# Two decoder-style blocks on one core: block 1's norm-to-feature steps rearranged, and the FFN up product fed a 512-wide operand

**Trace summary.** The page is one execution under the profiler, slowest core; times in us unless marked ns, Lnnn a source line. Parts: engine busy times, 40 slices in busy tenths (PEclk is TensorE's granted clock), DMA queues, the critical chain, the costliest instruction groups (busy, mean ns, idle before and its releaser), DMA issues. The chain is left out here.

```text
span 1828.8 us, 24810 instructions
## 1 busy us (share of the span) xinstructions
PE 1669.9 (91%) x9673; PEld 1390.6 (76%) x9673; DVE 1060.8 (58%) x1777; ACT 808.6 (44%) x1382; POOL 258.8 (14%) x319
## 2 busy tenths in 40 slices
PE   7988999989889999889789989999999796989996
PEld 6666999876668998777557678888787594679985
DVE  5685676456856785544665654444432747567754
ACT  6454555354545554432144543333212632465543
POOL 2000013600020116100000001111531000001171
PEclk9999999999999999999899999999999898989998
DMA  7455665545569555532065433333223251146651
GB/s 241 150 187 161 184 183 174 193 148 161 175 179 255 157 162 174 171 98 70 23 207 162 146 108 92 92 93 110 74 97 110 93 155 47 49 122 183 187 180 54
DMA packets 265978, 256.36 MB, mean 140 GB/s; under 512 B 8777, under 2 KB 208717, under 8 KB 265606
## 3 DMA queue, kind: packets, MB, share of 16 engines
q1 hardware_dynamic: 262582, 244.85, 43.8%
q0 software_dynamic: 3104, 9.85, 1.6%
q10 hardware_dynamic: 176, 0.07, 0.0%
HBM read 253.64 MB, written 1.10 MB: 139 GB/s over the span
## 5 line engine op out<-in xcount | busy, mean ns | idle before, releaser
L1122 DVE TENSOR_TENSOR wL<-ring,wH 128x1024 fp32r<-128x1024 f32 (+2 forms) x364 | 453.5, 1251 | 327.8 <-ACT wH L1622 324.7
L1622 ACT ACTIVATE wH<-ring 128x1024 fp32r<-128x1024 f32 (+2 forms) x364 | 376.4, 1040 | 327.7 <-PE psv L547 314.9
L547 PE MATMUL psv<-hH,wH 128*128 128x256 f32 (+1 forms) x1504 | 473.7, 315 | 18.6 <-issue 14.3
L547 PE MATMUL psv<-hL,wH 128*128 128x256 f32 (+1 forms) x1504 | 471.6, 314 | 0.0
L547 PE MATMUL psv<-hH,wL 128*128 128x256 f32 (+1 forms) x1504 | 471.6, 314 | 0.0
L547 PEld LDWEIGHTS psv<-hH,wH 128*128 128x128 f32 x1504 | 290.7, 193 | 39.2 <-issue 18.9
L547 PEld LDWEIGHTS psv<-hH,wL 128*128 128x128 f32 x1504 | 290.3, 193 | 15.9
L547 PEld LDWEIGHTS psv<-hL,wH 128*128 128x128 f32 x1504 | 290.5, 193 | 15.6
L1723 ACT ACTIVATE scr<-psv,colp 128x256 f32<-128x256 f32 (+1 forms) x176 | 109.0, 619 | 327.5 <-PE psv L547 327.2
L547 PE MATMUL psv<-wH,hH 128*128 128x512 f32 (+2 forms) x468 | 185.1, 396 | 42.2 <-DVE wL L1122 26.8
L1233 DVE SCALAR_TENSOR_TENSOR scr<-psv,colp,scr 128x255 f32<-128x255 f32 (+1 forms) x176 | 96.5, 548 | 203.8 <-ACT scr L1723 203.6
(11 more groups left out here) (225 smaller groups left out, 1893.6 us busy)
## 6 DMA issues: line engine op xcount, KB each, us to landing
ring<-in_w_up SPq DMA_DIRECT2D x176, 512.0 KB, 5.2
ring<-in_w_mod SPq DMA_DIRECT2D x96, 512.0 KB, 4.8
ring<-in_w_down SPq DMA_DIRECT2D x88, 512.0 KB, 4.0
ring<-in_w_in SPq DMA_DIRECT2D x52, 512.0 KB, 4.7
ring<-in_w_out SPq DMA_DIRECT2D x32, 512.0 KB, 4.6
ring<-in_w_in SPq DMA_DIRECT2D x8, 384.0 KB, 5.0
ring<-in_w_in SPq DMA_DIRECT2D x8, 288.0 KB, 6.9
ring<-in_w_ukv SPq DMA_DIRECT2D x4, 512.0 KB, 4.0
```

The lines of the kernel that those rows point to most:

```text
L547: return pe.matmul(o, a, b, start=start, stop=stop, skip_group_check=True)
L1122: v.tensor_tensor(lo, raw, hi.bitcast(F32), ALU.subtract).then_inc(piece_split, told("piece_split", p))
L1622: return ac.activation(o, i, ACT.Copy)
```

**Timings so far.**

| | before |
|---|---|
| median of 3 runs | 1827.22 us (1825.40 to 1827.28) |
| profiled execution, own time | 1830.56 us |
| profiled execution, span of the trace | 1828.8 us |
| TensorE matmul busy | 1669.9 us (91%) |
| TensorE weight load busy | 1390.6 us (76%) |
| VectorE busy | 1060.8 us (58%) |
| ScalarE busy | 808.6 us (44%) |
| GpSimd busy | 258.8 us (14%) |
| DMA | 256.36 MB, mean 140 GB/s |
| mean granted TensorE clock | 0.961 |

**Computes.**

```python
# block 1, each of two layers
h = rmsnorm(x, attn_norm[l])                        # x: (1, 256, 1024)
c_q, c_kv, k_r, q_d, k_d, v_d = jnp.split(h @ w_in[l], split_at, axis=-1)
mixed = jnp.concatenate([mla(...), dilated(...)], axis=-1)
x = x + mixed @ w_out[l]
x = x + conv_ffn(rmsnorm(x, ffn_norm[l]), w_up[l], conv_w[l], conv_b[l], w_down[l])

def rmsnorm(x, g):
    return x * lax.rsqrt(jnp.mean(x * x, axis=-1, keepdims=True) + EPS) * g

def conv_ffn(h, w_up, conv_w, conv_b, w_down):      # w_up: 1024 x 5632, w_down: 2816 x 1024
    u = depthwise_conv3(h @ w_up, conv_w) + conv_b  # along the tokens
    g, up = jnp.split(u, 2, axis=-1)
    return (jax.nn.silu(g) * up) @ w_down
# block 2, each of two layers: attention + Fourier + Hyena mixers and a conv_ffn,
# each with modulation (silu(c) @ w_mod + b_mod) of its normed input and its output
```

**Change tried.** In block 1 the norm's gain is loaded as a row, broadcast to 128 partitions (`gain_row`), and multiplied in with the row scale in one VectorE instruction (`normalise1`). `hH` is then copied straight from the transposes' PSUM banks by ScalarE, bank by bank, and `hL` is subtracted from the same banks by VectorE (`high_features1`, `low_features1`); TensorE waits per bank (`have_rows`) in the first product. The second tile's sum of squares is taken in two halves (`half_sum`, `other_half`). The next stage's first weight piece is split ahead of the features. Square-root tables are loaded by hand-placed activations. The modulation row is put ahead of the transposes and its column behind the first product; one modulation step of layer 1 moves into the attention. `hH` and `hL` become halves of one tensor, and the up product of every 256-token FFN (both layers of block 1, the last of block 2) takes both as one 512-column operand (`tile_joint`); the two halves of the bank are summed into SBUF by ScalarE and VectorE, and the taps then read SBUF. In the last rows of a product (`tail`) a piece is handed back as soon as it has been used.

```diff
@@ -112,8 +112,8 @@
         ring = sb("ring", [P, SLOTS, CH])
         xs = sb("xs", [P, 4, D])
 
-        hH = sb("hH", [P, KD, 512], FR)
-        hL = sb("hL", [P, KD, 512], FR)
+        hHL = sb("hHL", [P, 2, KD, 512], FR)
+        hH, hL = hHL[:, 0, :, :], hHL[:, 1, :, :]
 
...
@@ -385,7 +389,7 @@
 
 
         MOD1 = [{"start": [], "pairs": {0: 0, 2: 1, 4: 2, 6: 3}, "ffn": [4]},
-                {"start": [5], "pairs": {0: 6, 2: 7, 4: 8, 6: 9}, "ffn": [10, 11]}]
+                {"start": [5], "pairs": {0: 6, 2: 7, 4: 8, 6: 9, 8: 10}, "ffn": [11]}]
         MOD2 = [{"start": [0], "heads": [1], "pairs": {0: 2, 2: 3, 4: 4, 6: 5, 8: 6, 10: 7}, "ffn": [8, 9], "end": [10, 11]},
                 {"start": [], "heads": [], "pairs": {}, "ffn": [], "end": []}]
...
@@ -615,6 +619,24 @@
                         transposes(kind, (ph, "hT", t), [(xn[:, t % 2, (k0 + k) * P:(k0 + k + 1) * P], slice(k * P, k * P + P))
                                                         for k in range(4)])
 
+            def to_features1(ph, cs, spare):
+
+                for c in cs:
+                    pe.wait_ge(cond_silu, at("cond_silu", "all"))
+                    pe.wait_ge(cond_pads, at("cond_pads", "fold"))
+                    modulation_row(0, c, "S")
+                for t in range(NT):
+                    pe.wait_ge(rows_normalised, at("rows_normalised", ph, t))
+                    for kind, k0 in (("V", 0), ("S", 4)):
+                        transposes(kind, (ph, "hT", t), [(xn[:, t, (k0 + k) * P:(k0 + k + 1) * P], slice(k * P, k * P + P)) for k in range(4)])
+                    keep_clock("V", spare[t], P)
+
+            def have_rows(ph, t, k):
+
+                if k % 4 == 0:
+                    kind = "VS"[k // 4]
+                    pe.wait_ge(FREE[kind], at(kind + "_free", ph, "hT", t))
+
             def have_features(ph, tiles, spare=0):
                 keep_clock("V", spare)
...
-                owed.extend([piece_used] * (n - m))
-
-            def project_split(tiles, ns, key, kinds="VS", off=0, tail=False):
+                        if i == len(banks) - 1:
+                            owed.append(piece_used)
+
+            def project_split(tiles, ns, key, kinds="VS", off=0, tail=False, head=None):
 
                 banks = [(t, kinds[t % 2], open_(kinds[t % 2], *key, t), n) for t, n in zip(tiles, ns)]
                 for bank_, q, w in piece_order(banks, KD // 2, tail):
...
@@ -767,12 +792,30 @@
                         accum(b[:, HYW:512], [(dftF[:, t, SEQ + f * P:SEQ + (f + 1) * P], hdif[:, t, :]) for t in range(NT)],
                               "V", (ph, "KF", f))
 
+            def tile_joint(*key, head=None):
+
+                w = piece()
+                b = open_("V", *key)
+                for k in range(KD):
+                    if head:
+                        have_rows(head, NT - 1, k)
+                    settle(mm(b.rearrange("p (s n) -> p s n", s=2), w[0][:, k, :], hHL[:, :, k, 0:SEQ], k == 0, False))
+                    ins = mm(b[:, 0:SEQ], w[1][:, k, :], hH[:, k, 0:SEQ], False, k == KD - 1)
+                ins.then_inc(V_full, mark("V_full", *key))
+                owed.append(piece_used)
+
             def ffn(ph, ntok, tiles, act):
                 for j in range(NJ):
                     if ph == ("b1", L - 1) and j in FILTER_AT:
                         hyena_filter(*FILTER_AT[j])
                     for g in range(2):
-                        tile_split(ntok, ph, "up", j, g)
+                        if ntok == SEQ:
+                            tile_joint(ph, "up", j, g, head=ph + ("ffn",) if ph[0] == "b1" and (j, g) == (0, 0) else None)
+                        else:
+                            tile_split(ntok, ph, "up", j, g)
+                    if ph[0] == "b1" and j == 0:
+                        for c in MOD1[ph[1]]["ffn"]:
+                            modulation_col(0, c, "S")
                 banks = [(t, h, "VS"[t % 2], open_("VS"[t % 2], ph, "down", t, h)) for t in tiles for h in range(2)]
...
 
             pe.wait_ge(ident_in, at("ident_in", "all"))
             keep_clock("V", 12, P)
-            pe.wait_ge(first_rows_in, at("first_rows_in", "all"))
-            transposes("V", ("first_cols",), [(stage[0:16, 0, :], slice(0, 16))], 16)
             for l in range(L):
                 ph = ("b1", l)
-                to_features(ph + ("mix",), range(NT), 0, MOD1[l]["start"])
-                if l == 0:
-                    keep_clock("V", 10, P)
-                have_features(ph + ("mix",), range(NT), (0, 4)[l])
+                to_features1(ph + ("mix",), MOD1[l]["start"], (4, 6))
                 for i, n in enumerate((QL, KVL + ROPE, 512)):
-                    project_split(range(NT), [n] * NT, (ph, "in", i))
+                    project_split(range(NT), [n] * NT, (ph, "in", i), head=None if i else ph + ("mix",))
+                    if i == 0:
+                        for c in MOD1[l]["start"]:
+                            modulation_col(0, c, "S")
                     if l == 0 and i == 0:
                         pe.wait_ge(rows_in, at("rows_in", "all"))
...
@@ -946,6 +981,7 @@
         def _(sp):
             for t in range(NT):
                 sp.dma_start(xs[:, t, :], A["x"][0, t * P:(t + 1) * P, :]).then_inc(x_in[t], mark("x_in", t, by=16) and 16)
+            sp.dma_start(gain_row, A["attn_norm"][0:1, :].to_broadcast([P, D])).then_inc(first_gain_in, mark("first_gain_in", "all", by=16))
             for i, (kin, n, parts) in enumerate(chunks):
                 if i == SLOTS:
...
@@ -1028,6 +1067,9 @@
                     for h0, h1_ in ((0, 5), (5, 8)):
                         load(bands[h0], bass.AP(tab_dram.tensor, 512 * h0, [[1, P], [512, h1_ - h0], [1, TOEP]]),
                              "table_spread", "all")
+                gp.wait_ge(V_free, at("V_free", ("b1", l), "qkT", 1, 2))
+                gp.wait_ge(S_free, at("S_free", ("b1", l), "qkT", 1, 3))
+                load(gain_row, A["ffn_norm"][l:l + 1, :].to_broadcast([P, D]), "gain_row_in", "ffn", l)
                 if l == L - 1:
...
@@ -1167,17 +1206,39 @@
                 for i in range(len(tiles) + 1, len(mod[1]) + 1):
                     modulation_step(*mod, i)
 
-            def add_down(ph):
-
-                def add(t):
-                    if t >= NT:
-                        return
-                    for h in range(2):
-                        v.wait_ge(FULL["VS"[t]], at("VS"[t] + "_full", ph, "down", t, h))
-                        b = bank("VS"[t], ph, "down", t, h)
-                        x = xs[:, t, h * 512:(h + 1) * 512]
-                        v.tensor_tensor(x, x, b[:, :], ALU.add).then_inc(FREE["VS"[t]], told("VS"[t] + "_free", ph, "down", t, h))
-                return add
+            def add_down(ph, t, h):
+
+                kind = "VS"[t]
+                v.wait_ge(FULL[kind], at(kind + "_full", ph, "down", t, h))
+                x = xs[:, t, h * 512:(h + 1) * 512]
+                v.tensor_tensor(x, x, bank(kind, ph, "down", t, h), ALU.add).then_inc(FREE[kind], told(kind + "_free", ph, "down", t, h))
+
+            def add_out(ph, t, c):
+
+                v.wait_ge(V_full, at("V_full", ph, "out", c, t))
+                x = xs[:, t, c * 512:(c + 1) * 512]
+                v.tensor_tensor(x, x, bank("V", ph, "out", c, t), ALU.add).then_inc(V_free, told("V_free", ph, "out", c, t))
+
+            def normalise1(ph, l, t):
+
+                v.wait_ge(root_ready, at("root_ready", ph, t))
+                inverse(rr[:, t:t + 1], ss[:, t:t + 1], root[:, t:t + 1])
+                if (ph[2], l) == ("mix", 0):
+                    v.wait_ge(first_gain_in, at("first_gain_in", "all"))
+                else:
+                    v.wait_ge(gain_row_in, at("gain_row_in", ph[2], l))
+                v.scalar_tensor_tensor(xn[:, t, :], xs[:, t, :], rr[:, t:t + 1], gain_row, ALU.mult, ALU.mult).then_inc(rows_normalised, told("rows_normalised", ph, t))
+
+            def low_features1(ph, cs):
+
+                for t in range(NT):
+                    c = slice(t * P, (t + 1) * P)
+                    for kind, k0 in (("V", 0), ("S", 4)):
+                        v.wait_ge(feat_high, at("feat_high", ph, t, k0))
+                        for m in cs:
+                            v.wait_ge(S_free, at("S_free", "modrow", 0, m))
+                        v.tensor_tensor(hL[:, k0:k0 + 4, c], bank(kind, ph, "hT", t).rearrange("p (k n) -> p k n", k=4), hH[:, k0:k0 + 4, c].bitcast(F32),
+                                        ALU.subtract).then_inc(FREE[kind], told(kind + "_free", ph, "hT", t))
 
             def attention(ph, units, l=0, mods={}, heads=None):
...
@@ -1312,6 +1373,31 @@
 
                         taps(b[g], cbuf(2 * j + g)[:, 0:ntok], ntok, None, col(wname, l * 132 + 88 + u), False).then_inc(V_free, told("V_free", ph, "up", j, g))
 
+            def ffn_taps_joint(ph, wname, l, cs=()):
+
+                def add_taps(n):
+                    j, g = divmod(n, 2)
```

(167 more changed lines are left out.)

37 lines of the change are left out of this document (17 added, 20 removed).

**Estimate beforehand.** TensorE was taken to bound the up stages, and a serial chain of other engines the transitions. Terms 13 + 12 + 2 + 2 - 3 gave 26 us off 1827, so 1801 us, range 1789 to 1814.

**Effect.** New time over old: 0.9822, so faster.

The changed kernel takes 1794.79 us in the median of four runs (1792.91 to 1795.38) against 1827.25 us; the ratio is 0.9822 with a 95% interval of 0.9808 to 0.9836, so 32.5 us less. The profiled execution took 1792.91 us.

A forecast was written before the change was run, and what follows sets the result against it.

The forecast's parts named there:

- The two main terms: Up product of the 256-token FFNs saves about 13 us; transitions before layer 0's FFN and layer 1's mixer save 12.
- 6 us less at layer 0's FFN and as much before layer 1's mixer: Block 1's transitions: 13.4 us from layer 0's output product to up falls to 7 to 8; likewise before layer 1's mixer.
- TensorE should stay the limit: Up stages: VectorE's load rises from 2.1 to about 2.5 us of a 2.8 us tile, so TensorE still bounds them.
- way to the other side: Up stages: VectorE becomes the limit at 3.2 us a tile, losing 40 us, 1853 us total; chance of slower 0.04.
- in layer 1's FFN an earlier start is mostly given back: 2 us: Transition to layer 1's FFN: weights arrive late (4.42 us ring wait), so an earlier start gains only 2 us.
- the start gives perhaps 2: Kernel's start: the change saves perhaps 2 us there.
- 3 us back on TensorE: Modulation columns and a step moved into the attention put about 3 us back on TensorE.

**Why the prediction was right, and where it was wrong.**

The forecast was 1801 us, a gain of 26; measured was 1794.8, a gain of 32.5. The direction and the range held. The two main terms did not hold as they were sized: the forecast gave the joint up operand (high and low features side by side, so two matmuls a weight row instead of three) 13 us and all the rest 13; by the medians the runs give 7 to 8 and about 26. That the sum came within 6 us is in part luck: one term was too large and the other too small.

**Main cause: the transitions of block 1.** With the up product put back to three matmuls a row and everything else as changed, the kernel took 1801.87 us against 1828.09 before, so the transitions and what hangs on them are worth 26 us. The pauses of TensorE's products from layer 0's output product to its FFN, on to layer 1's mixer, and to layer 1's FFN fell from 13.4, 14.2 and 12.9 us to 7.0, 7.3 and 7.0, by 19.2 in all. The largest part is the eviction: with the features copied out of PSUM first and split from SBUF in whole tiles, the kernel took 1815.67 us, 20.9 more. Of these 11.3 lie in the three pauses, more than half of what they had lost. Another 6.1 lie in the kernel's start, but most of them are not part of the gain, since that kernel began its first output product at 151.06 us, 4.6 later than the kernel before. Most of the rest lies in stretches that this edit does not touch. The other parts were priced one by one at single pauses, in one run: splitting the first weights late costs 1.9 us, waiting for all banks 1.1, one whole square sum 0.4.

**Step "6 us less at layer 0's FFN and as much before layer 1's mixer": right in size, incomplete in its reasons.** The traces show 6.4 and 7.0. The forecast named half a square sum, no second eviction pass and a first matmul that needs one bank. At layer 0's FFN the eviction and the banks give 3.3 us and the square sum 0.4, of which the gain in the row scale takes 0.5 back. Two parts that it did not name give as much as was missing: the modulation products moved out of the pause (1.4) and the first weights split ahead of the features (1.0).

**Step "TensorE should stay the limit", by which the joint operand saves 13 us: wrong in layer 1.** In layer 0 a weight row went from 0.360 us to 0.347, as forecast, and taking the joint form away cost 4.5 us there. In layer 1 it cost 0.3 us. There VectorE also makes block 2's filter and, with the added sum, is busy 26.27 of 27.00 us early in the stage; TensorE waits 0.9, 1.8 and 0.5 us for split weights. This was the mechanism that the forecast named as its way to the other side; it came true in part of one stage of three. It was not alone: the first of these waits stands behind a weight piece for which ScalarE had waited 1.97 us, and where no piece came late (in the kernel that splits the features from SBUF again) the waits of this stage made 1.4 us instead of 3.4. In block 2's last up stage a row took 0.353 us in the profiled execution, and taking the joint form away cost 2.3 us.

**A term that the forecast did not have: the down products.** They end 1.9 us later after the up stage in both layers of block 1, and 0.4 in block 2. The taps now read SBUF and end later, and behind them ScalarE loads the square-root table before it splits the down weights. Without that load 1.3 to 1.4 us of the 1.9 vanished. But the next norms paid them back: 1.0 us ahead of layer 1 and about 1.3 ahead of block 2, so the kernel without the load took 1793.57 us in one run, the same time. The Trainium skill, page "ScalarE: Activation LUTs", section "What ACT_TABLE_LOAD costs", states about 1283 ns for the load and a drain of about 1380 ns besides, for every switch to a different set. The trace agrees on the load (1.28 us); the activation before it ends at 301.68 us, the load begins at 301.69 and the next activation at 302.99, so no drain shows here, and the measurement decides.

**Step "in layer 1's FFN an earlier start is mostly given back: 2 us": wrong.** That pause gave 5.8 us, and the up stage behind it another 5.7, nearly all of it (5.4) without the joint operand. The forecast read the late weights as fixed. They were late because the weights of two modulation steps (block 2's modulation products, which are worked on during block 1; 2 MB each) stood in the ring ahead of the up weights. So the up loads were issued from 536.8 us on, just when those of block 2's constants began (537.0). The change moved one step into the attention. With that move alone, on the kernel before, the up loads were issued 13 us ahead of the constants, the 4.3 us wait went and the up stage took 144.2 us instead of 151.7. About 3 us of the 7.5 are TensorE's clock: in the kernel before the stage began at a granted clock of 0.66 over 5 us after the pause, and rows were slow again behind the wait; with the step moved it began at 1.00. The move made the pause ahead of the stage 1.7 us and the attention 1.2 us longer, and the kernel 2.5 us faster by the medians (ratio 0.9974, 0.9961 to 0.9988).

**Steps "the start gives perhaps 2" and "3 us back on TensorE": about right.** Layer 0's output product begins 1.5 us earlier; the attention of layer 1 is 0.8 us longer, and a modulation column behind a first product takes 0.8 us (179.64 to 180.45), three times.

What stays open: why the row of the joint product takes 0.347 us in some stages and 0.353 in others, with the same instructions; and some 6 us in block 2 by which the two profiled executions differ; that the two lie 5.2 us further apart than the medians may be the same thing, which is not shown. Whether the earlier hand-back of pieces has a share in them was not tried; in block 2's first attention kernels that have it (119.8 to 123.3 us) and kernels that lack it (122.3 to 123.3) overlap.

**What to carry to other kernels.**

At a transition, write down the serial chain from the last matmul to the next first one and count the passes over the data: here one pass less and banks instead of tiles gave more than a cheaper matmul over three whole stages. A saving on the limiting engine that adds work to a second one is to be checked stage by stage, since the second engine's load differs where other work shares the stage. Before a wait for a DMA is taken as fixed, look at what stands ahead of it in the queue.

**What the runs showed of the hardware.**

The same pair of matmuls, 512 and 256 columns from the same tensors, took 0.347 us in block 2's last up stage in three profiled kernels and 0.353 in two, steadily at a granted clock of 1.00 once the slow first rows were past, while three matmuls of 256 took 0.360 wherever they were measured at that clock. VectorE's tap of 255 columns took 0.48 us alone and 0.80 to 0.84 us where GpSimd was working beside it (298.13 and 298.97 us in the changed kernel). After its pause of 7.0 us in the changed kernel layer 0's up stage ran at a granted clock of 1.00 (the 2.4 GHz level) from its first matmul. After 13.4 us in the kernel before it began at 0.66 over its first 5 us, and the slow rows at the lower level cost some 1.5 us. The length of the pause alone does not decide it: in the kernel before with the joint operand as its only change the same stage began at 1.00 after 13.0 us. Block 2's last up stage began at about the lower level, 1.2 GHz, in both kernels (0.53 and 0.50 over 5 us), 17.8 and 17.3 us after the last matmul of the output product.
